# Moving the low parts of the gate and up units from GpSimd to VectorE

## The diff under test

The low parts of features 2 to 21 (units 14 to 153) are made in VectorE's program, in the iterations before the feature's own: in the first (even) iteration of feature f the units j = 0, 1, 2 of feature f + 1, in the second (odd) one the units j = 3 to 6, both between the convolution and the multiplication. GpSimd keeps the seven units of feature 1, then waits for all units to be split and goes on to the weights of the next stage as before.

```diff
@@ gate_up, GpSimd @@
         pool.memset(gp[:, 0:2], 0.0).then_inc(zeroed, 1)
-        for n in range(7, 7 * NF):
+        for n in range(7, 14):
             half.unit_lo(pool, n)
+        pool.wait_ge(half.unit_split, 7 * NF)
         for f in tiles.HEAD:
             tiles.weights_low(pool, f)
@@ gate_up, VectorE, the end of iteration t @@
             conv(t)
             if t == 0:
                 half.plus(dve, 1, 0)
                 half.plus(dve, 1, 1)
+            if t >= 2 and f + 1 < NF:
+                for n in range(7 * (f + 1), 7 * (f + 1) + 3) if p == 0 else range(7 * (f + 1) + 3, 7 * (f + 2)):
+                    if n == 14:
+                        dve.wait_ge(half.unit_split, 14)
+                    half.unit_lo(dve, n)
             multiply(t)
```

## What the kernel has to compute

```python
D_MODEL = 1024; D_FF = 2816; FFN_CONV = 3      # 1024 prompt rows and 8 x 16 sample rows
def _conv_ffn(h, conv_st, w_g, w_u, conv_w, conv_b, w_d):
    L = h.shape[1]
    g = h @ w_g
    u = h @ w_u
    gp = jnp.concatenate([conv_st.astype(g.dtype), g], axis=1)
    gc = conv_b + sum(conv_w[j] * gp[:, j:j + L] for j in range(FFN_CONV))
    y = (jax.nn.gelu(gc) * u) @ w_d
    return y, gp[:, -(FFN_CONV - 1):]
```

## Where the time went without the edit

| | value |
|---|---|
| median of three runs | 1404.32 us |
| profiled execution | 1402.22 us, span 1400.4 us |
| TensorE matmuls busy, whole span | 1363.7 us, 97% |
| VectorE busy, whole span | 776.8 us, 55% |
| GpSimd busy, whole span | 520.4 us, 37% |
| 800 to 840 us: TensorE / VectorE / ScalarE / GpSimd busy | 40.00 / 26.53 / 12.82 / 17.07 us |
| chain that ended last | TensorE 92%, VectorE 3%, GpSimd 1% |
| unit low parts on GpSimd in w_lo / f_units | 75 + 29 / 35 + 15, of 1299 ns median for most |

### Its profile

How to read it: one execution, slowest core, us unless ns; L and a number is a source line. 1 busy time by engine, 2 the same in 40 slices (tenths; PEclk the granted TensorE clock), 3 DMA queues, 4 the chain that set the end, 5 groups by cost and what they waited for, 6 DMA issues and landing times.

```text
span 1400.4 us, 23237 instructions
## 1 busy us (share of the span) xinstructions
PE 1363.7 (97%) x9267; PEld 1236.0 (88%) x9267; DVE 776.8 (55%) x1401; ACT 471.4 (34%) x970; POOL 520.4 (37%) x496
## 2 busy tenths in 40 slices
PE   7999999999999999988999999999999999999997
PEld 6988888889998788878999999999999888888886
DVE  4444131457642455798666666666666576333435
ACT  6341242234332144664333333333333351120212
POOL 5130342457642344543444434344443261120200
PEclk9999999999999999999999999999999999999999
DMA  6222632244336765221212222121212671130203
GB/s 246 70 81 83 214 116 82 88 164 153 111 102 233 263 210 177 71 85 57 85 58 85 74 70 88 63 86 57 85 68 74 226 283 64 64 128 26 103 15 120
DMA packets 81754, 158.56 MB, mean 113 GB/s; under 512 B 6967, under 2 KB 42579, under 8 KB 81135
## 3 DMA queue, kind: packets, MB, share of 16 engines
q1 hardware_dynamic: 81503, 157.01, 32.4%
q10 hardware_dynamic: 144, 0.07, 0.0%
HBM read 110.71 MB, written 46.34 MB: 112 GB/s over the span
## 4 chain that ended last, share of the span: by engine, by line
PE 92%; DVE 3%; DMA 1%; ACT 1%; issue 1%; POOL 1%; SPq 0%; DVEq 0%; ACTq 0%; POOLq 0%
PE bank L93 17%; PE bank L95 17%; PE bank L94 17%; PE bank L110 11%; PE bank L112 11%; PE bank L111 11%; PE bank L2033 1%; PE bank L1225 1%; PE bank L1282 1%; PE bank L1300 1%; PE bank L1986 1%; DMA m_t_in<-scratch_pT 1%; PE bank L2016 1%; PE bank L2045 0%; PE bank L2015 0%
## 5 line engine op out<-in xcount | busy, mean ns | idle before, releaser
L307 POOL TENSOR_TENSOR w_lo<-w_raw,w_hi 128x512 fp32r<-128x512 f32 x75 | 109.1, 1468 | 165.4 <-ACT w_hi L302 165.4
L2747 DVE TENSOR_TENSOR d_x<-bank,d_x 128x512 f32<-128x512 f32 x126 | 85.2, 688 | 136.9 <-PE bank L95 136.8
L930 POOL TENSOR_TENSOR w_lo<-w_raw,w_hi 128x1024 fp32r<-128x1024 f32 x33 | 79.0, 2408 | 134.4 <-ACT w_hi L1007 134.4
L110 PE MATMUL bank<-f_t_hi,w_hi 128*128 128x256 f32 (+1 forms) x412 | 121.4, 295 | 4.4 <-ACT f_u L2322 2.5
L111 PE MATMUL bank<-f_t_lo,w_hi 128*128 128x256 f32 (+1 forms) x412 | 121.1, 294 | 0.0
L112 PE MATMUL bank<-f_t_hi,w_lo 128*128 128x256 f32 (+1 forms) x412 | 121.0, 294 | 0.0
L93 PE MATMUL bank<-w_hi,p_h1T_hi 128*128 128x512 f32 x288 | 114.0, 396 | 0.9 <-POOL w_lo L930 0.9
L93 PE MATMUL bank<-w_hi,d_a_hi 128*128 128x512 f32 x288 | 113.8, 395 | 0.0
L94 PE MATMUL bank<-w_lo,d_a_hi 128*128 128x512 f32 x288 | 113.7, 395 | 0.0
L95 PE MATMUL bank<-w_hi,d_a_lo 128*128 128x512 f32 x288 | 113.6, 395 | 0.0
L94 PE MATMUL bank<-w_lo,p_h1T_hi 128*128 128x512 f32 x288 | 113.0, 392 | 0.0
(11 more groups left out here) (323 smaller groups left out, 3659.7 us busy)
## 6 DMA issues: line engine op xcount, KB each, us to landing
w_raw<-in_w SPq DMA_DIRECT2D x81, 512.0 KB, 4.5
e_a_lo<-scratch_act SPq DMA_DIRECT2D x22, 576.0 KB, 6.9
scratch_pN<-p_n_out SPq DMA_DIRECT2D x36, 256.0 KB, 2.1
c_lo<-in_w SPq DMA_DIRECT2D x16, 512.0 KB, 6.5
scratch_act<-c_hi SPq DMA_DIRECT2D x22, 320.0 KB, 2.1
scratch_pT<-p_t_out SPq DMA_DIRECT2D x36, 192.0 KB, 1.9
scratch_act<-c_lo SPq DMA_DIRECT2D x22, 256.0 KB, 2.0
p_arena<-in_x SPq DMA_DIRECT2D x9, 512.0 KB, 6.0
```

Source lines behind the costliest of these rows:

```text
L110: pe.matmul(out, stat[0], mov[0], start=start, stop=False, skip_group_check=True)
L307: pool.tensor_tensor(lo, self.unit_source(n), hi.bitcast(F32), ALU.subtract).then_inc(self.unit_split, 1)
L930: pool.tensor_tensor(w_lo[:, i % NS_, :], raw[:, i % 2, :], w_hi[:, i % NS_, :].bitcast(F32), ALU.subtract).then_inc(g["piece_split"], 1)
L2747: dve.tensor_tensor(x, bank[DOWN_BANKS[n % 8]], x, ALU.add).then_inc(added.sem, 1)
```

## A guess before measuring

The prediction took TensorE to bound the gate-and-up stage: 3.19 us less 0.79, plus some tenth for semaphores, is about 2.5 us per wait; twenty waits add 50 us, giving 1455 us, range 1443 to 1472.

## Timing with the edit

The edit cost 4.3% of the run time.

The kernel takes 1462.42 us after the change (four runs, 1461.98 to 1463.02) against 1403.99 us before in the same comparison: a ratio of 1.0431, with an interval of 1.0415 to 1.0448, or 58.4 us more. The profiled execution has a span of 1460.9 us, against 1400.4 us.

The account below looks back on a forecast made before the run.

Parts of the forecast that it names:

- TensorE is the bound, and VectorE has time for the work: Gate-and-up stage: TensorE issues matmuls without a wait; VectorE has idle time for 140 subtractions of about 0.69 us.
- The wait: about 2.5 us per feature: Odd iterations: fourth unit ready at 851.15, wanted at 847.96; 3.19 us less 0.79, plus some tenth for semaphores.
- the saving: VectorE's convolution: its first operation over 384 columns falls from 1.41 to 0.62 us without GpSimd's subtractions beside it, 0.79 us back.
- The other units follow in time: Units five to seven, behind the fourth on VectorE, come faster than TensorE asks; the multiplication behind them meets its later deadline.
- Twenty waits of 2.5 us, 50 us, 1455 us: Whole kernel: one TensorE wait in each of 20 features adds 50 us, rest untouched, giving 1455 us.
- The way to the other side: VectorE beside quiet GpSimd: addition, convolution, subtraction almost fit into 1.76 us, time stays about 1404 us; within 0.3%: 0.03.

## Looking back

### Why the prediction was right, and what it left out

The main cause of the slowdown is the place of one subtraction. The low part of the fourth unit (j = 3) of each feature stands in VectorE's order behind an addition that needs the last product of an odd iteration, and behind the convolution, while TensorE needs that unit only one product (1.76 us) after that same product. TensorE therefore waits 2.16 us in each of 20 features. With all 140 subtractions left on VectorE and only the four of an odd iteration moved ahead of the addition, the kernel took 1403.31 us, 1.0008 times the time before (0.9994 to 1.0022); with the order of the change and only that one unit per feature on VectorE it took 1466.6 us, against 1462.42 us with all seven.

- *TensorE is the bound, and VectorE has time for the work.* Right. With the subtractions moved ahead, VectorE was busy 283.73 of 400 us and TensorE 400.00.
- *The wait: about 2.5 us per feature.* The forecast took the old convolution's end plus a subtraction of 0.69 us, less 0.79 us for a convolution freed of GpSimd, plus a tenth for semaphores. Measured: 0.68 us for the subtraction, a wait of 2.16 us, and a feature without a fall of the clock longer by about 2.4 us (24.7 against 22.3), since TensorE's first matmul after the wait came 2.31 us behind its pace and the one after it 0.08 us later still. Right, and so was the saving: the operation over 384 columns went from 1.38 to 0.48 us in the mean.
- *The other units follow in time.* Right: in the changed kernel TensorE has 20 waits for VectorE's subtractions, one for each feature, and its other waits are those of the kernel before. The margin is a matter of one product: with the fourth unit given back to GpSimd, the fifth was made where the fourth had been, and TensorE waited 0.39 us for it instead of 2.16.
- *Twenty waits of 2.5 us, 50 us, 1455 us.* The sum lacked a term. The measured 58.4 us hold about 48 us of waits with restarts (20 x 2.4), and the clock besides, which the forecast put at nothing: after about every second wait TensorE's granted clock fell to 0.50 for some 3.4 us, which made the feature 1.5 us longer still. With the waits mostly filled by repeated matmuls the clock stayed at 1.00 and the kernel took 1449.91 us, 12.5 us less. The range, 1443 to 1472 us, held 1462.42 us, but its upper half was meant for longer waits and not for the clock: that it had room for both is luck.
- *The way to the other side, a VectorE sped up several times by a quiet GpSimd.* The speed-up is there, but the convolution still took from 846.02 to 848.59 us where TensorE wanted the unit at 847.02.

### What to carry to other kernels

Work that is moved to an engine with idle time takes on that engine's order: ask behind which wait it now stands, and when its reader needs it, before summing busy times. Here 140 operations cost 58 us with four of every seven behind an addition and a convolution, and nothing that could be measured with those four in the gap in front of both. Where TensorE is the bound, count each new wait with its restart, and look at the granted clock in the microseconds after it.

### What the runs showed of the hardware

**TensorE's clock after a short wait.** After waits of 2.16 us the granted clock fell to 0.50 (1.2 GHz) in nine of 19 features, in one of them 1.4 us after TensorE had started again (823.03 and 824.4 us); matmuls of 320 columns then followed each other at 0.27 us instead of 0.15. After waits of 0.39 us it did not fall, nor after those of about 0.3 us that were left when TensorE filled most of each wait with repeated matmuls. The Trainium skill, "TensorE: Matmul & The Clock Gate", section "HAM oscillation — how this bites in real kernels", describes a kernel whose matmul bursts are separated by waits and that pays for the lower clock again after each. This trace agrees that waits bring the clock down over and over, 9 times in 19, but not after every one; what decides which is left open.

**VectorE beside GpSimd.** VectorE's operations by form, 700 to 1080 us (count, busy us, mean ns, idle before), before the change:

```profile
L325 DVE TENSOR_TENSOR f_plus<-f_plus,w_raw 128x512 f32<-128x512 f32 x18 | 30.0, 1667 | 0.6
...
L2505 DVE TENSOR_SCALAR c_lo<-f_gate_prompt,f_taps 128x384 f32<-128x384 f32 x17 | 23.5, 1381 | 2.3
```

and after it, with GpSimd quiet in that stretch:

```profile
L325 DVE TENSOR_TENSOR f_plus<-f_plus,w_raw 128x512 f32<-128x512 f32 x15 | 10.4, 692 | 0.5
...
L2506 DVE TENSOR_SCALAR c_lo<-f_gate_prompt,f_taps 128x384 f32<-128x384 f32 x15 | 7.2, 480 | 2.1
```

The same two forms take 692 instead of 1667 ns and 480 instead of 1381 ns. Over the whole span these two and two more (the operation of line 2505 over 640 columns, 1442 to 613 ns, and the sum of line 322, 1066 to 686 ns) take 62 us less. This is most of why 140 more operations of 0.69 us, 96 us, raised VectorE's busy time by only 20.5 us. The row of GpSimd beside the operation over 384 columns that started at 846.96 us and took 1.41 us, before the change:

```profile
845.61 2.55 POOL L307 TENSOR_TENSOR w_lo<-w_raw,w_hi 128x512 fp32r<-128x512 f32 x2
```

It is the overlap that costs, and not GpSimd's work as such. With only the fourth unit of each feature on VectorE, GpSimd still made 120 subtractions, but none beside the operation over 384 columns, which took 480 ns there too. In the same kernel the operation over 640 columns took 0.61 us where it had started 0.3 us ahead of a subtraction, and 1.35 to 1.74 us in the other features; the operation behind it took 1371 ns in the mean instead of 885. The Trainium skill, "SBUF — State Buffer", section "SBUF: two separate sides", states that VectorE and GpSimd hold a shared pair of ports in turn, each for a whole instruction, when VectorE has two inputs in SBUF or a fast mode. The numbers agree: a subtraction of GpSimd takes 1.3 us, and beside it the operation over 384 columns lost 0.9 us and the sum 1.0 us.
